# One expert load issued between the gated MLP's weight loads, and 4 MB loads for most of the last turn of a mixture-of-experts layer

## The diff under test

The third expert load of the first turn (slot 2, load 2 of pair 0) is issued between the two loads of `w_gmlp_out`, after `pv_done` has reached its last value, and is left out of the first turn's own sequence. In the last turn loads 0 to 19 are issued as ten loads of 4 MB, each into two slots and once both are free; loads 20 to 23 stay single. TensorE waits for the odd slots' own semaphores from load 20 on only. The order of the loads and the bytes are the same otherwise.

```diff
+SINGLES = 20
@@ sync engine
         for k in range(n_early):
+            if k == L_GM + 1:
+
+                sp.wait_ge(pv_done, UNITS)
+                moe_load(2, 2, 0)
             if k >= RAW:
                 sp.wait_ge(lo_ready, first_piece[k - RAW + 1])
...
         for k in range(2 * LOADS):
             s = ORDER[k % RING]
+            if k == 2:
+                continue
             if k < RING:
...
-        for k in range(2 * LOADS):
+        for k in range(0, SINGLES, 2):
+            s = TURNS[k % TURN]
+            sp.wait_ge(moe_free, before_end * (2 * LOADS) + (k + 2))
+            sp.dma_start(ring[:, s:s + 2, :].rearrange("p s n -> p (s n)"),
+                         w_moe[PAIRS - 2 + k // LOADS, k % LOADS // 2, :, :, :].rearrange("p s n -> p (s n)")).then_inc(
+                             moe_in[s], 16)
+        for k in range(SINGLES, 2 * LOADS):
             sp.wait_ge(moe_free, before_end * (2 * LOADS) + (k + 1))
             s = TURNS[k % TURN]
             moe_load(s, k % LOADS, PAIRS - 2 + k // LOADS, moe_last[s // 2] if s % 2 else None)
@@ TensorE, arrived(m)
-                    elif last_turn:
-                        eng.wait_ge(moe_last[s // 2], 16 * (k // TURN + 1))
+                    elif last_turn and k >= SINGLES:
+                        eng.wait_ge(moe_last[s // 2], 16)
```

More of the change, by code:

```diff
@@ L342, in _, with moe_load @@
             sp.dma_start(h[:, b, :], xv[:, b, :]).then_inc(x_in[b], 16)
+        def moe_load(s, m, expert_pair, done=None):
+            src = w_moe[expert_pair, m // 2, :, m % 2, :]
+            sp.dma_start(ring[:, s, :], src).then_inc(done or moe_in[s], 16)
         for k in range(n_early):
+            if k == L_GM + 1:
+                sp.wait_ge(pv_done, UNITS)
+                moe_load(2, 2, 0)
             if k >= RAW:
@@ L362, in _ @@
                     btab_in, 16)
-        def moe_load(s, m, expert_pair, done=None):
-            src = w_moe[expert_pair, m // 2, :, m % 2, :]
-            sp.dma_start(ring[:, s, :], src).then_inc(done or moe_in[s], 16)
         for k in range(2 * LOADS):
             s = ORDER[k % RING]
+            if k == 2:
+                continue
             if k < RING:
```

## The computation

```python
n = rmsnorm(h); z = n @ w_in                       # 12 attention heads, gated MLP, 2 gates
att = dilated_attention(q, k, v, rel_bias)         # -> @ w_att_out
gm = spatial_gating(u_raw, v_raw, ...)             # -> @ w_gmlp_out
h = h + (gates[0] * y_att + gates[1] * y_gm) @ w_out
# mixture of experts: top 4 of 32, every expert's weights are read
gu = xe @ w_gate_up[e] + b_gate_up[e]              # [tokens, 1024] @ [1024, 2048]
act = glu * sigmoid(1.702 * glu) * (lin + 1.0)     # clamped at 7
h = h + gate * (act @ w_down[e] + b_down[e])       # [tokens, 1024] @ [1024, 1024]
h = h + sigmoid(rmsnorm(h) @ w_ple_gate) * (p @ w_ple_proj)
out = rmsnorm(h)
```

## The kernel as it stood

| what | before |
|---|---|
| median of 3 runs | 1184.66 us (1182.69 to 1185.13) |
| the profiled execution | 1182.17 us, span 1180.4 us |
| PE busy | 1100.1 us (93%) |
| HBM read | 448.03 MB, 380 GB/s over the span |
| chain that ended last, by engine | PE 57%, DMA 32%, DVE 8% |
| 4 MB expert loads | 72, 29.0 us from issue to landing |
| 2 MB expert loads | 48, 23.1 us from issue to landing |

### One profiled run, no edit

How to read it: one execution, slowest core, us unless ns; L and a number is a source line. 1 busy time by engine, 2 the same in 40 slices (tenths; PEclk the granted TensorE clock), 3 DMA queues, 4 the chain that set the end, 5 groups by cost and what they waited for, 6 DMA issues and landing times.

```text
span 1180.4 us, 11931 instructions
## 1 busy us (share of the span) xinstructions
PE 1100.1 (93%) x5049; PEld 505.8 (43%) x5049; DVE 294.3 (25%) x392; ACT 235.4 (20%) x308; POOL 29.8 (3%) x36
## 2 busy tenths in 40 slices
PE   6999999999999998989899989998999999999887
PEld 5987887633333332323232323232323232333235
DVE  4466576521111111202020202020202020211035
ACT  4555734211101020102010201020102010202033
POOL 1400000000000000000000000000000000000001
PEclk9999999999999999999999999999999999999999
DMA  9852447999999999999999999999999999999970
GB/s 313 290 214 107 161 157 286 424 420 428 434 429 432 430 430 432 432 432 432 432 433 431 431 433 431 430 435 430 431 433 433 431 431 434 421 429 428 426 331 36
DMA packets 27000, 449.52 MB, mean 381 GB/s; under 512 B 3039, under 2 KB 6779, under 8 KB 9468
## 3 DMA queue, kind: packets, MB, share of 16 engines
q1 hardware_dynamic: 25456, 444.89, 89.4%
q10 hardware_dynamic: 956, 2.36, 0.7%
q0 software_dynamic: 560, 1.86, 0.4%
HBM read 448.03 MB, written 1.07 MB: 380 GB/s over the span
## 4 chain that ended last, share of the span: by engine, by line
PE 57%; DMA 32%; DVE 8%; issue 2%; ACT 0%; DVEq 0%; SPq 0%; POOLq 0%; POOL 0%; ACTq 0%
PE ps L1396 33%; DMA ring<-in_w_moe 31%; PE ps L1082 6%; PE ps L1084 5%; PE ps L1083 5%; DVE work L1025 2%; DVE work L1021 2%; DVE work L1020 1%; PE ps L1364 1%; PE ps L1425 1%; DVE stage L1029 1%; PE ps L1456 1%; DMA ring<-in_w_in 1%; PE ps L1156 1%; PE ps L1434 1%
## 5 line engine op out<-in xcount | busy, mean ns | idle before, releaser
L1396 PE MATMUL ps<-ring,xt 128*64 128x512 f32 x2048 | 458.5, 605 | 38.9 <-DMA ring<-in_w_moe 38.9
L1396 PEld LDWEIGHTS ps<-ring,xt 128*64 128x64 f32 x2048 | 145.9, 139 | 344.2 <-issue 283.1
L1396 PE MATMUL ps<-ring,stage 128*64 128x512 f32 x1024 | 224.2, 596 | 0.0
L1020 DVE TENSOR_SCALAR work<-ps 128x512 f32<-128x512 f32 x32 | 22.0, 688 | 456.3 <-PE ps L1396 456.3
L1396 PEld LDWEIGHTS ps<-ring,stage 128*64 128x64 f32 x1024 | 72.2, 137 | 145.0 <-issue 144.4
L665 ACT ACTIVATE work<-work 128x512 f32<-128x512 f32 x32 | 20.2, 630 | 561.4 <-DVE work L1020 561.4
L1034 DVE TENSOR_TENSOR h<-h,ps 128x1024 f32<-128x1024 f32 x32 | 39.1, 1221 | 311.6 <-PE ps L1456 311.1
L751 DVE TENSOR_TENSOR w_lo<-ring,w_hi 128x2048 fp32r<-128x2048 f32 x29 | 70.4, 2426 | 49.0 <-ACT w_hi L499 48.9
L1082 PE MATMUL ps<-w_hi,x_hi 128*128 128x512 f32 (+1 forms) x160 | 62.0, 388 | 0.2 <-issue 0.2
L1084 PE MATMUL ps<-w_lo,x_hi 128*128 128x512 f32 (+1 forms) x160 | 60.7, 379 | 0.0
L1083 PE MATMUL ps<-w_hi,x_lo 128*128 128x512 f32 (+1 forms) x160 | 60.7, 379 | 0.0
(11 more groups left out here) (192 smaller groups left out, 811.8 us busy)
## 6 DMA issues: line engine op xcount, KB each, us to landing
ring<-in_w_moe SPq DMA_DIRECT2D x72, 4096.0 KB, 29.0
ring<-in_w_moe SPq DMA_DIRECT2D x48, 2048.0 KB, 23.1
ring<-in_w_in SPq DMA_DIRECT2D x10, 2048.0 KB, 7.8
ring<-in_w_out SPq DMA_DIRECT2D x2, 2048.0 KB, 7.5
ring<-in_w_ple_gate SPq DMA_DIRECT2D x2, 2048.0 KB, 35.0
ring<-in_w_in SPq DMA_DIRECT2D x3, 1024.0 KB, 9.8
ring<-in_w_gmlp_out SPq DMA_DIRECT2D x1, 2048.0 KB, 7.9
ring<-by_dist SPq DMA_DIRECT2D x1, 1536.0 KB, 10.6
```

Source lines behind the costliest of these rows:

```text
L1020: eng.tensor_scalar(glu[:, s, :], bank(s), LIMIT, None, ALU.min).then_inc(glu_ready, 1)
L1396: last = eng.matmul(o[r, :], x[:, r], w[:, e, cw, n0:n0 + BLKN], start=False, stop=stop, skip_group_check=True)
```

## On the chip

The edit hardly moved the run time (+0.37%).

The changed kernel takes 1188.89 us (median of 20 runs, 1184.46 to 1191.26), the kernel before 1184.96 us (median of 20, 1182.04 to 1186.70). The ratio is 1.0037, with a 95% interval of 1.0028 to 1.0045: slower by 4.4 us (3.3 to 5.3). The medians alone are 3.9 us apart. The profiled execution of the changed kernel was its fastest, 1184.46 us with a span of 1182.7 us. Its trace is set beside the span of 1180.4 us of before, and the two differ by 2.3 us. The lines move in the changed kernel: the experts' matmuls, L1396, are now L1409. The 2 MB expert loads are issued from L347, the mixers' weights from L363, and the 4 MB loads of the last turn from L409.

A forecast was written before the change was run, and what follows sets the result against it. From about 440 us to the end of the expert loads the DMA engines were taken as the bound. Adding 3.4 - 0.9 = 2.5 us to 1184.66 us gave 1187.1 us, between 1183.5 and 1190.0.

The forecast's parts named there:

- grain: Last turn's end: loads 18 and 19 land together, leaving TensorE 5.39 us of work instead of 1.96; 3.4 us slower.
- The step: Early load, first turn: nine loads finish some 5 us sooner, engines idle until the tenth at 236.94 us; no gain.
- the rival: First turn: tenth load starts sooner, 4.9 us come off, kernel about 1182.3 us; faster by over 0.2% had chance 0.12.
- The stream with 4 MB loads: Last turn: 42 MB take 97.1 us at 432 GB/s instead of 98.0 at 428; stream ends about 0.9 us earlier.
- The sum: Whole kernel: 3.4 - 0.9 = 2.5 us slower than the 1184.66 us of before.

## Afterwards

### Why the prediction was right, and where it was off

The forecast was 1187.1 us, slower, between 1183.5 and 1190.0 us. Measured were 1188.89 us (ratio 1.0037, interval 1.0028 to 1.0045).

**The main cause: the last two up-projection loads land together.** The prediction put 3.4 us on the path for this, and it is what makes the kernel slower. TensorE's stretch from the last landing to the activation grew from 1.96 to 5.39 us in the profiled executions, and everything behind it took 62.0 us in both. When only these two loads were joined in the kernel before, and nothing else was changed, the kernel took 1190.39 us against 1184.53 (ratio 1.0041, interval 1.0026 to 1.0055). With only these two single again in the full change it took 1186.12 us (ratio 1.0005, 0.9993 to 1.0017). In the loop the prediction put no cost on the same grain, since the loads are the bound there and TensorE's late work is taken up by the next wait. The last turn shows such a case: TensorE began the last pair's products 3.45 us later than before (1092.29 against 1088.84), and the last load still landed 1.12 us earlier. Behind the last up-projection nothing takes it up.

**The early load brings little: right, by a mechanism that was half wrong.** The step said that the nine loads would finish some 5 us sooner, that the DMA engines would then idle until the tenth load, issued at 236.9 us, and that the gain would be zero. The tenth load is indeed not issued sooner (236.80 against 236.94), so the rival, that the whole 4.9 us come off the bound stretch, didn't happen. But most of the 4.9 us were gone already at 208 to 216 us, where the engines moved 2.11 MB in place of 3.45: the queue issues one load from 200 to 215.5 us, as each waits for a slot that the mixers still use, and the load moved away had bridged that wait. The engines were less busy from 236 to 240 us (0.76 in place of 0.94), which is about 1 us of idle time and not 5. The gain wasn't quite zero in the traces either. Counted from the same products of the attention, the first wait for a load in the stretch that the loads bind ended after 366.64 to 367.07 us in four traces with the early load and after 367.29 to 367.61 in three without it, 0.6 us apart on average. A fifth trace with the early load is left out, as its clock was low (0.91 from 216 to 236 us). In the times this is too small to be seen: with the early load alone the kernel took 1184.89 us against 1184.53 (ratio 0.9997, 0.9984 to 1.0009). In the Trainium skill, "DMA: Bandwidth & Descriptors", section "Anatomy of one DMA", it is the issuing sequencer that waits on a semaphore, before it dispatches, while the DMA engines only work off their queues. The trace agrees: with the queue's instruction held until 208.89 us, the engines' share from 208 to 212 us was 0.58.

**The stream with 4 MB loads: 0.9 us were counted as a gain.** From the end of that first wait to the last up-projection landing it took 645.92 and 645.84 us with the full change and 645.28 with the last turn's 4 MB loads alone. With the last turn's up-projection in single loads it took 645.96 us before and 646.67 with the early load alone, and 645.93 us where only the last two were joined. Windows at 1070 to 1100 us have 431 in place of 428 GB/s. The averages are 0.5 us apart, traces with the same grain differ by 0.6 to 0.7 us among themselves, and the first traces of the two kernels are 0.04 us apart (645.92 and 645.96).

**The sum was too small, and its agreement with the first trace is luck.** The terms were + 3.4 for the grain, - 0.9 for the 4 MB loads and nothing for the early load, 2.5 us. In the profiled executions it was + 3.43 for the grain and - 1.12 for an earlier last landing, 2.3 us. But 1.08 of these 1.12 us were there when that first wait ended (469.43 us against 470.51), long before the last turn: they belong to the early part, which the prediction put at nothing (0.13 of them to an earlier start of the attention's products with V), and not to the 4 MB loads. The medians moved by 3.9 us, the ratio says 4.4, and what is missing is a term that the prediction left out. The fastest executions of the two kernels are 2.4 us apart (1184.46 and 1182.04), as the sum says, and the slowest 4.6 (1191.26 and 1186.70), so the missing cost falls in the slower executions.

**The candidate for the rest is TensorE's clock; it isn't shown.** When only the last two loads were joined, TensorE waited 5.91 us for them, its granted clock went to 0.50, and the stretch behind took 7.38 us in place of 5.39. In the Trainium skill, "TensorE: Matmul & The Clock Gate", section "What's actually happening", the array's clock is 1.2 GHz after idleness and 2.4 GHz after activity, and that trace agrees with it: 0.50 and 1.00 of full speed. In both profiled executions of the full change the wait was 2.1 to 2.2 us and the stretch 5.39 us, and neither was one of its slower executions (1184.46 and 1187.45 us). Three things speak for the clock. Another wait of TensorE of about 2 us, near 50 us, is followed by the lower clock in four of eight traces and costs 1.5 us there (last section). Of the first 20 executions of the full change, the six slowest (1190.60 to 1191.26 us) all have a mean granted clock of 0.977, and the three fastest 0.987 to 0.988; the 52 executions of the kernel before that were run beside the experiments have none under 0.981. And with ten small matmuls in place of the wait, no execution took longer than 1188.81 us, while 16 of 32 did without them (a bound picked after the runs). Against it stands that these ten matmuls left the median where it was, 1188.04 us against 1188.12. None of the slower executions was profiled, so 1 to 2 us of the measured outcome stay without a shown cause.

### What to carry to other kernels

Before you join the last loads ahead of a stage that nothing overlaps, count how much work the consumer has left once the last one has landed. Here joining the last two up-projection loads raised that from 1.96 to 5.39 us, and in the one trace in which TensorE waited longer for them, 5.91 us, a lower clock came on top (7.38 us). In a stretch where the stream is the bound and the next wait takes up the consumer's late work, larger loads did no harm here, and gave little: 431 or 432 in place of 428 GB/s. A load moved into an idle stretch gains only what isn't idle again at its old place, so look at what it bridged there, and at when the next load's buffer comes free. And when a sum agrees with one trace, check it term by term: here two wrong terms nearly cancelled.

### What the runs showed of the hardware

The same instructions before the changed part varied by up to 3.55 us from one execution to the next: the attention's products with V that began at 102.90 us before began at 102.77 to 106.32 us in the other seven profiled executions. Part of it is there by 50 us, and 1.5 us of it go with TensorE's clock. In all eight executions TensorE stands still for 1.96 to 1.98 us near 50 us. Here is the first product behind this wait, and a window just after it (stretch, length, PE busy, granted clock, DMA share, GB/s), in the kernel before and then in the repetition of the full change:

```profile
49.88 0.36 PE L1082 MATMUL ps<-x_hi,w_hi 128*128 128x256 f32 x1 [1.96 <-issue]
52.00:54.00 2.00, 2.00 (x19) 1.00 0.96 410
```

```profile
51.01 0.36 PE L1095 MATMUL ps<-x_hi,w_hi 128*128 128x256 f32 x1 [1.98 <-issue]
52.00:54.00 2.00, 2.00 (x11) 0.50 0.91 328
```

In four executions the clock from 52 to 54 us was 1.00, and the next group of twelve small products in the chain began 11.44 to 11.46 us behind the wait's end. In the other four it was 0.50 to 0.58, and the group began 12.90 to 12.95 us behind it. The first four began the products with V at 102.77 to 103.60 us, the others at 105.42 to 106.32. So the same wait, to within 0.02 us, was followed by either clock, and these runs don't show what decides it.

A difference of two profiled spans under 3.5 us therefore says little until both are counted from a common point.
